# Tile 1 and tile 2 mixed inside the first FFN, later mixers split over two FFNs, and the rows of gate2 held in the fc2 buffers

### What does this kernel compute?

```python
mod = jax.nn.silu(c) @ w_ada + b_ada
shift1, scale1, gate1, shift2, scale2, gate2 = split(mod, 6)
h = rms_norm(x, norm1_pre) * (1.0 + scale1) + shift1
z = h @ w_in
y_a = spatial_gating(z[..., : 2 * D_A], ...)     # gelu, layer norm of v, 128-token chunks
y_b = multiscale_pool(z[..., 2 * D_A:], ...)     # causal windows of 2, 4, 8, 16
mix = concatenate([y_a, y_b]) @ w_out
x = x + gate1 * rms_norm(mix, norm1_post)
h = rms_norm(x, norm2_pre) * (1.0 + scale2) + shift2
f = square(relu(h @ w_fc1)) @ w_fc2              # 1024 -> 4096 -> 1024
x = x + gate2 * rms_norm(f, norm2_post)
```

### What does the change do?

The mixers of tile 1 and tile 2 are both woven into the first FFN (table `FIRST`). From then on a mixer is in two halves: up to the layer norm of v (m = 1, 3 to 7, 9) in steps 9 to 13 of the FFN two tiles ahead (`AHEAD2`), the rest (m = 8, 10, 11) in steps 1, 3 and 4 of the FFN one tile ahead (`AHEAD1`), and norm 2 (m = 13 to 15) in its steps 12 to 15 (`NORM2`). The pooling becomes stage 9, the projection of v stage 7. gate2's first four units are loaded into the fc2 buffers (slots 8 and 9), the last four into `fc1_sb` slots 2 and 3 as soon as the sums of shift2 let those go; its running sum moves from unit to unit. Slabs 0 to 3, fc1 quarter 1 and quarter 2 are issued later, behind waits on those sums. gate2's bias is added by VectorE to one row, in place of two matmuls. VectorE does stages 10 and 11 of tile 0 ahead of the sum of scale2, and tile 1's norm 1 and half of gate2's sum ahead of the first FFN. The third x tile is loaded at the start, and later x tiles are loaded at step 5 instead of 6. The write-back of fc2 slabs to their bf16 copy keeps its number, with other tiles for single slabs (table `WB`). Waits of all engines are moved to match.

```diff
+AHEAD2 = {9: (1,), 10: (3,), 11: (4,), 12: (5,), 13: (6, 9, 7)}
+AHEAD1 = {1: (8,), 3: (10,), 4: (11,)}
+NORM2 = {12: 13, 14: 14, 15: 15}
+FIRST = {0: ((1, 4),), 1: ((1, 5),), 2: ((1, 6), (1, 9), (1, 7)), 4: ((1, 8),), 5: ((1, 10), (1, 11)), 7: ((2, 1),), 8: ((2, 3),),
+         9: ((2, 4),), 10: ((2, 5), (1, 13)), 11: ((2, 6), (2, 9), (2, 7), (1, 14)), 12: ((1, 15),), 13: ((2, 8),), 14: ((2, 10), (2, 11))}
...
+def stages(i, jp, nt):
+    if i == 0:
+        return FIRST.get(jp, ())
+    out = ()
+    if 3 <= i + 1 < nt:
+        out += tuple((i + 1, m) for m in AHEAD1.get(jp, ()))
+    if i + 2 < nt:
+        out += tuple((i + 2, m) for m in AHEAD2.get(jp, ()))
+    if i + 1 < nt and jp in NORM2:
+        out += ((i + 1, NORM2[jp]),)
+    return out
+def begun_by(i, nt):
+    return min(i + 3, nt)
+def mixed_by(i, nt):
+    return 3 if i == 0 else min(i + 2, nt)
...
+        def hx(t):
+            return t if t < 2 else (t - 1) % 2
...
-        def bada_row(gate):
-            if gate == 0:
-                return fc2buf[0:1, 2, :, :].rearrange("p j n -> p (j n)").bitcast(F32)
-            return xb[0:1, 2, 1024:2048]
+        bada_row = tmp[0:1, :, :].rearrange("p a c -> p (a c)")
+        bada_row2 = gp2[0:1, :]
         mrow = pt[0:1, :, 0:256]
...
-            if slot == 8:
-                return xb[:, 2, :]
+            if slot >= 8:
+                return fc2buf[:, 2 * slot - 16:2 * slot - 14, :, :].rearrange("p a j n -> p (a j n)").bitcast(F32)
             return fc1_flat[:, slot * 4096:(slot + 1) * 4096].bitcast(F32)
...
-        PAIR_HOME = ((4, 5, 6, 7), (0, 1, 2, 3), (8, 2, 3, 2))
+        PAIR_HOME = ((4, 5, 6, 7), (0, 1, 2, 3), (8, 9, 2, 3))
...
-            elif j > 0:
-                e.wait_ge(S["d_unit"], (14, 16, 20)[j - 1])
+            elif slot < 8:
+                e.wait_ge(S["d_unit"], 8 + 2 * slot + 2)
...
-            e.dma_start(out=bada_row(0), in_=bada_d[:, 0:1024]).then_inc(S["l_ba0"], 16)
+            e.dma_start(out=bada_row, in_=bada_d[:, 0:1024]).then_inc(S["l_ba0"], 16)
+            e.dma_start(out=bada_row2, in_=bada_d[:, 1024:2048]).then_inc(S["l_ba1"], 16)
...
             sp_x_load(e, 1)
-            e.dma_start(out=gp2[:], in_=n2pb_d[:, :]).then_inc(S["l_g2"], 16)
             for j in range(4):
                 sp_late(e, 2, j)
-            e.wait_ge(S["d_unit"], 18)
-            e.dma_start(out=bada_row(1), in_=bada_d[:, 1024:2048]).then_inc(S["l_ba1"], 16)
+            sp_x_load(e, 2)
+            e.wait_ge(S["d_gb"], 1)
+            e.dma_start(out=gp2[:], in_=n2pb_d[:, :]).then_inc(S["l_g2"], 16)
             for i in range(NT):
                 for jp in range(16):
...
-                    if jp == 6 and i + 2 < NT:
+                    if jp == 5 and i > 0 and i + 2 < NT:
...
-            if G == 2:
-                e.wait_ge(S["p_ada"], NB)
+            if G < 4:
+                e.wait_ge(S["d_unit"], 19 if G < 2 else 21)
             e.dma_start(out=fc2buf[:, G % 4, :, :], in_=slab_rows(fc2_d, G % 16)).then_inc(S["f2p%d" % (G % 4)], 16)
...
-            if c < 3:
-                e.wait_ge(S["p_red"], 1 if c < 2 else 2)
-            else:
-                e.wait_ge(S["d_unit"], 24)
+            e.wait_ge(S["p_red"], 1 if c < 2 else c)
             e.dma_start(out=fc1_sb[:, fc1_home(c), :, :].rearrange("p k n -> p (k n)"),
...
-            e.wait_ge(S["p_ada"], NB - 1)
-            for G in range(2):
-                pool_slab(e, G)
             pool_mix(e, 0, 8)
             pool_fc1(e, 0)
+            pool_slab(e, 0)
+            pool_slab(e, 1)
             pool_fc1(e, 1)
-            pool_slab(e, 2)
-            pool_slab(e, 3)
-            pool_fc1(e, 2)
             for i in range(NT):
                 for jp in range(16):
...
                         pool_slab(e, n + 2)
-                    if n == 3:
+                    elif n == 1:
+                        pool_slab(e, 2)
+                        pool_slab(e, 3)
+                        pool_fc1(e, 2)
+                    if n == 5:
                         pool_fc1(e, 3)
-                    if i + 1 < NT:
-                        pool_mix(e, i + 1, jp)
+                    for t, m in stages(i, jp, NT):
+                        pool_mix(e, t, m)
                 pool_slab(e, 16 * i + 18)
                 pool_slab(e, 16 * i + 19)
...
+        def pe_norm1(e, t):
+            if t == 2:
+                e.wait_ge(S["d_gm"], 8)
+            elif t > 0:
+                e.wait_ge(S["d_gm"], 4 * t)
+            pe_transposes(e, MB, "a_h1", "d_h1", "p_t1", t)
+        def pe_norm2(e, i):
+            if i == 0:
+                e.wait_ge(S["d_gp"], 4)
+            elif i == 1:
+                e.wait_ge(S["a_vg"], 6)
+            else:
+                e.wait_ge(S["a_vg"], 2 * begun_by(i - 1, NT))
+                e.wait_ge(S["d_gm"], 4 * mixed_by(i - 1, NT))
+            pe_transposes(e, n2_banks(i), "a_h2", "d_h2", "p_t2", i)
...
-            acc = unit(v, 0)
+            acc = unit(v, 0 if v < 2 else 7)
...
-                e.wait_ge(S["l_ba1"], 16)
+                e.wait_ge(S["a_vg"], 4)
                 for hf in range(2):
-                    cols = slice(hf * 512, (hf + 1) * 512)
-                    e.matmul(ps[:, MB[hf], :], lhsT=ones[:, :], rhs=acc[:, cols], start=True, stop=False)
-                    ins = e.matmul(ps[:, MB[hf], :], lhsT=ones[0:1, :], rhs=bada_row(1)[:, cols], start=False, stop=True)
+                    ins = e.matmul(ps[:, MB[hf], :], lhsT=ones[:, :], rhs=acc[:, hf * 512:(hf + 1) * 512],
+                                   start=True, stop=True)
             ins.then_inc(S["p_red"], 1)
...
                     if n == 3:
                         pe_late(e, 2)
-                    if n == 4:
-                        e.wait_ge(S["d_gp"], 6)
-                    if i + 1 < NT:
-                        pe_mix(e, i + 1, jp)
+                    for t, m in stages(i, jp, NT):
+                        pe_mix(e, t, m)
...
-            elif m == 6:
+            elif m == 9:
                 for g in range(4):
                     dve_pooling(e, step, i, g)
+            elif m == 7:
...
                 if k == 0:
-                    ins = e.tensor_scalar(out=unit(v, 0), in0=unit(v, 0), scalar1=scv[:, 0:1], scalar2=None, op0=ALU.mult)
-                else:
-                    e.wait_ge(S["d_unit"], 8 * v + k)
-                    ins = e.scalar_tensor_tensor(out=unit(v, 0), in0=unit(v, k), scalar=scv[:, k:k + 1], in1=unit(v, 0),
-                                                 op0=ALU.mult, op1=ALU.add)
-                ins.then_inc(S["d_unit"], 1)
+                    e.tensor_scalar(out=unit(v, 0), in0=unit(v, 0), scalar1=scv[:, 0:1], scalar2=None,
+                                    op0=ALU.mult).then_inc(S["d_unit"], 1)
+                    continue
+                e.wait_ge(S["d_unit"], 8 * v + k)
+                if v == 2 and k == 1:
+                    e.wait_ge(S["d_gb"], 1)
+                e.scalar_tensor_tensor(out=unit(v, 0 if v < 2 else k), in0=unit(v, k), scalar=scv[:, k:k + 1],
+                                       in1=unit(v, 0 if v < 2 else k - 1), op0=ALU.mult, op1=ALU.add).then_inc(S["d_unit"], 1)
+        def dve_gate2_bias(e):
+            e.wait_ge(S["l_ba1"], 16)
+            e.wait_ge(S["d_unit"], 17)
+            e.tensor_tensor(out=unit(2, 0)[0:1, :], in0=unit(2, 0)[0:1, :], in1=bada_row2, op=ALU.add).then_inc(S["d_gb"], 1)
+        def dve_gate2(e):
+            e.wait_ge(S["l_g2"], 16)
+            e.wait_ge(S["p_red"], 3)
+            for hf in range(2):
+                cols = slice(hf * 512, (hf + 1) * 512)
+                e.tensor_tensor(out=gp2[:, cols], in0=ps[:, MB[hf], :], in1=gp2[:, cols], op=ALU.mult).then_inc(S["d_gp"], 1)
...
-            dve_mix(e, step, 0, 6)
+            dve_mix(e, step, 0, 9)
+            dve_mix(e, step, 0, 7)
             for n in range(8, 11):
                 dve_ada(e, n)
             dve_mix(e, step, 0, 8)
             dve_ada(e, 11)
-            dve_late(e, 0, range(8))
             e.wait_ge(S["d_gp"], 4)
             dve_mix(e, step, 0, 10)
             dve_mix(e, step, 0, 11)
-            dve_late(e, 1, range(4))
+            dve_late(e, 0, range(8))
+            dve_mix(e, step, 1, 1)
             dve_mix(e, step, 0, 13)
             dve_mix(e, step, 0, 14)
-            dve_late(e, 1, range(4, 8))
+            dve_late(e, 1, range(8))
             dve_modulation(e, 1)
             e.wait_ge(S["d_mc"], 4)
             dve_mix(e, step, 0, 15)
+            dve_mix(e, step, 1, 3)
+            dve_late(e, 2, range(1))
+            dve_gate2_bias(e)
+            dve_late(e, 2, range(1, 4))
             for i in range(NT):
                 for jp in range(16):
-                    if i + 1 < NT and (jp > 1 or i == 0):
-                        dve_mix(e, step, i + 1, jp)
-                    if i == 0 and jp == 2:
-                        dve_late(e, 2, range(8))
+                    for t, m in stages(i, jp, NT):
```

(146 more changed lines are left out.)

39 lines of the change are left out of this document (17 added, 22 removed).

### Where does the old version spend its time?

How to read it: one execution, slowest core, us unless ns; L and a number is a source line. 1 busy time by engine, 2 the same in 40 slices (tenths; PEclk the granted TensorE clock), 3 DMA queues, 4 the chain that set the end, 5 groups by cost and what they waited for, 6 DMA issues and landing times.

```text
span 1383.8 us, 26778 instructions; the slowest of 8 cores (1374.2 to 1383.8 us)
## 1 busy us (share of the span) xinstructions
PE 1289.6 (93%) x8738; PEld 859.2 (62%) x8882; DVE 715.0 (52%) x1909; ACT 514.3 (37%) x1123; POOL 357.9 (26%) x360
## 2 busy tenths in 40 slices
PE   5893479999999999999999999999999999999996
PEld 1462246666767676766667676767676766767674
DVE  1357323646546564646474655556465646455421
ACT  0111212535344343425253534434352535353321
POOL 1010113443333323222222222232222222222231
PEclk9885668999999999999999999999999999999998
DMA  9999985899979686644445453535354443544353
GB/s 224 292 282 236 203 168 77 142 174 150 190 153 197 129 196 147 189 123 142 148 122 165 126 153 122 168 108 164 118 173 126 140 153 120 157 135 121 118 176 105
DMA packets 89755, 219.03 MB, mean 158 GB/s; under 512 B 5906, under 2 KB 6162, under 8 KB 85780
## 3 DMA queue, kind: packets, MB, share of 16 engines
q1 hardware_dynamic: 72180, 174.16, 41.2%
q0 software_dynamic: 17440, 43.16, 21.5%
HBM read 235.29 MB, written 25.17 MB: 188 GB/s over the span
## 4 chain that ended last, share of the span: by engine, by line
PE 90%; DMA 4%; DVE 3%; issue 2%; ACT 0%; SPq 0%; DVEq 0%; POOL 0%; ACTq 0%; POOLq 0%
PE ps L593 32%; PE ps L472 31%; PE ps L452 8%; PE ps L426 4%; PE ps L416 4%; PE ps L432 4%; DMA fc_sb<-wada 2%; PE ps L401 2%; PE ps L494 1%; DMA fc_sb<-wadb 1%; PE ps L488 1%; DVE fc_sb L905 1%; DMA fc2buf<-w_fc 1%; PE ps L440 1%; DVE xb L905 1%
## 5 line engine op out<-in xcount | busy, mean ns | idle before, releaser
L593 PE MATMUL ps<-hP,fc_sb 128*128 128x256 bf16 x4096 | 489.9, 275 | 4.2 <-ACT hP L618 4.2
L379 POOL TENSOR_TENSOR hid<-rl 128x512 bf16<-128x512 f32 x256 | 273.6, 1069 | 794.2 <-ACT rl L708 788.7
L472 PE MATMUL ps<-fc2buf,hid 128*128 128x512 bf16 x1936 | 468.3, 381 | 7.2 <-POOL hid L379 0.8
L593 PEld LDWEIGHTS ps<-hP,fc_sb 128*128 128x128 bf16 x4096 | 402.3, 99 | 92.3 <-issue 7.0
L472 PEld LDWEIGHTS ps<-fc2buf,hid 128*128 128x128 bf16 x2048 | 200.5, 98 | 194.0 <-issue 9.3
L708 ACT ACTIVATE rl<-ps 128x512 f32<-128x512 f32 x256 | 153.5, 600 | 389.3 <-PE ps L593 386.5
L452 PE MATMUL ps<-w_out_sb,yT 128*128 128x512 bf16 x496 | 118.3, 388 | 8.4 <-DVE tmp L860 7.4
L618 ACT ACTIVATE hP<-ps,mc 128x128 bf16<-128x128 bf16 x256 | 92.9, 467 | 60.8 <-PE ps L401 51.2
L452 PEld LDWEIGHTS ps<-w_out_sb,yT 128*128 128x128 bf16 x512 | 50.7, 99 | 70.9 <-issue 14.3
L673 ACT ACTIVATE junk<-ps 128x512 bf16<-128x512 f32 x64 | 38.2, 597 | 145.4 <-PE ps L452 145.4
L757 DVE TENSOR_SCALAR hP<-ps,mc 128x128 bf16<-128x128 bf16 x256 | 67.5, 336 | 44.1 <-PE ps L401 43.0
(11 more groups left out here) (95 smaller groups left out, 1007.5 us busy)
## 6 DMA issues: line engine op xcount, KB each, us to landing
fc2buf<-fc2s SPq DMA_DIRECT2D x200, 512.0 KB, 4.4
fc2buf<-w_fc POOLq DMA_DIRECT2D x56, 512.0 KB, 8.0
xb<-x SPq DMA_DIRECT2D x16, 1024.0 KB, 8.0
out<-xb SPq DMA_DIRECT2D x32, 512.0 KB, 6.5
fc_sb<-wada SPq DMA_DIRECT2D x12, 1024.0 KB, 38.0
fc_sb<-wadb SPq DMA_DIRECT2D x11, 1024.0 KB, 21.9
fc_sb<-w_fc POOLq DMA_DIRECT2D x4, 2048.0 KB, 24.7
fc2s<-fc2buf SPq DMA_DIRECT2D x16, 512.0 KB, 7.5
```

Of the source, the lines that this page charges most:

```text
L379: e.tensor_tensor(out=hid[:, jp % 3, :], in0=rl[:, jp % 2, :], in1=rl[:, jp % 2, :], op=ALU.mult).then_inc(S["g_hid"], 1)
L472: ins = e.matmul(ps[:, 2 * s + hf, :], lhsT=hid[:, jp % 3, jj * T + s * 128:jj * T + (s + 1) * 128], rhs=fc2buf[:, sl, jj, hf * 512:(hf + ...
L593: ins = e.matmul(ps[:, FB[jp % 2], jj * T:(jj + 1) * T], lhsT=fc1_sb[:, fc1_home(jp // 4), k, (j % 8) * 128:(j % 8 + 1) * 128], rhs=h2T[:, ...
```

### What were the times without the change?

| what | value |
|---|---|
| time, three runs | 1423.93 us median (1384.97, 1423.93, 1616.77) |
| the profiled execution, its time | 1385.53 us |
| its span (slowest core; the others 1374.2 to 1383.6) | 1383.8 us |
| TensorE matmuls, busy | 1289.6 us (93%) |
| VectorE / ScalarE / GpSimd busy | 715.0 / 514.3 / 357.9 us |
| mean granted TensorE clock, slowest core | 0.954 |
| share of TensorE in the chain that ended last | 90% |
| DMA moved | 219.03 MB, mean 158 GB/s |

### What was predicted before the run?

TensorE was taken as the bound, so only the start could shorten: 31 us off, 3 us and 2 us added back, net 26 us from 1385 us, giving 1359 us, range 1342 to 1386 us.

### What happened to the run time?

New time over old: 1.0891, so slower.

| | before | after |
|---|---|---|
| time, median of the runs | 1404.59 us (1384.97 to 1616.77, 4 runs) | 1530.32 us (1499.93 to 1631.48, 4 runs) |
| profiled execution, time / span | 1385.53 / 1383.8 us | 1499.93 / 1498.3 us |
| TensorE matmuls, busy | 1289.6 us (93%) | 1328.8 us (89%) |
| VectorE, busy | 715.0 us (52%) | 688.5 us (46%) |
| share of TensorE / VectorE in the chain that ended last | 90% / 3% | 55% / 20% |

The kernel became slower. The ratio after to before is 1.0891, with a 95% interval of 1.0625 to 1.1157; it leaves out the runs in which a die was disturbed, which the medians and ranges hold, and so rests on two runs of the change, 1499.93 and 1517.06 us (the faster alone gives 1.083). The forecast was 1359 us.

The account below looks back on a forecast made before the run.

Parts of the forecast that it names:

- TensorE is the bound in the steady part, and that part can't get shorter: Steady part after the first FFN starts: TensorE busy 79.48 of 80 us, bf16 matmuls unchanged, so only the start can shorten.
- The strongest way to no gain: Steps 13 to 15: VectorE 2 us late for norm 2's transposes in each of 14 tiles, 28 us back, about 1387 us.
- slower by over 2%: Whole kernel: chance 0.09 of this outcome, against 0.44 for faster by over 2% and 0.47 for within 2%.
- The wait of 24.3 us for gate2: Start, step 3: TensorE's wait for gate2's last row blocks goes, since they land earlier in the slabs' buffers; 24.3 us off.
- the two pairs of bias matmuls: Start: these matmuls on TensorE go, 4.1 us off.
- the 3 us put down for the clock: Start: about 3 us off, since a step's fc1 took 3.59 us behind the gate2 wait and 2.27 us before it.
- forecast saving of 31 us: Start: 24.3 us for the gate2 wait, 4.1 us for bias matmuls and about 3 us for the clock.
- 3 for the order on VectorE: Before the first FFN: scale2's sum behind tile 0's output stages, tile 1's norm ahead of norm 2; later start, 3 us added.
- 2 for new waits: Start: TensorE may now wait for the first slab and tile 1's transposes; 2 us added.

### Why was the prediction wrong?

The main cause of the slowdown is the new place of two stages on VectorE, which works through its program in order: norm 2's row scaling now stands behind the pooling and the layer norm of the next tile, and the spatial gating behind the end of the FFN before. From the second FFN on, TensorE had two new waits in almost every FFN, 13 for norm 2's scaled rows (`hbf`, 2.5 us each in the mean) and 13 for the output projection's input (`yT`, 3.3 us each). Behind 21 of these 26 waits, 16 matmuls took 4.7 to 5.3 us in place of 3.62 us, since the granted clock had fallen (means of 0.69 and 0.67 in the two stretches looked at). Together this is 75.5 us of waiting and about 35 us of low clock. With the second half of a mixer started two steps later, the kernel took 1435.35 us; with norm 2's scaling ahead of the pooling, 1439.56 us; with both, 1389.19 us, against 1499.93 us of the change in its profiled execution and 1385.53 us before. Both moves together bring a tile from 83.94 us to 75.29 us, against 75.22 us in the kernel before.

Point by point:

1. *TensorE is the bound in the steady part, and that part can't get shorter.* True, but the prediction then took it as unable to get longer. It counted work (VectorE busy 44 of 80 us) and not the order of work. VectorE became less busy with the change (688.5 against 715.0 us in a longer span), and TensorE waited for it all the same, 8.7 us in each tile with the low clock behind the waits. This is the step that failed.

2. *The strongest way to no gain: VectorE late by 2 us at norm 2's transposes, 28 us in 14 tiles.* The place was right, and the waits alone were near it, 32.8 us in 13 FFNs. What the sum left out is the low clock behind 11 of them, 18.3 us more, and the move that removed both gave 60.4 us, twice the 28 us. The prediction also let this case end near 1387 us and gave slower by over 2% a chance of 0.09, though the order of the stages in the diff could have told it: pooling, about 9 us, and the layer norm, about 5 us, stand ahead of norm 2's scaling in VectorE's program.

3. *The wait for `yT` was not foreseen.* Stage 8 went to step 1 of an FFN. There VectorE is still ending the FFN before: in one tile of the trace from 860.15 to 869.2 us, and only then does it form what GpSimd needs for `yT`, while TensorE waits from 869.8 to 873.07 us. With the three stages two steps later, 65.4 us came back. The prediction had no term for this wait, which is the larger half of the loss.

4. *The wait of 24.3 us for gate2 and the two pairs of bias matmuls go.* They did. TensorE takes gate2 without a wait:

```profile
172.42 2.27 PE L648 MATMUL ps<-hP,fc_sb 128*128 128x256 bf16 x16
...
176.62 2.27 PE L577 MATMUL ps<-fc_sb,ones_sb 128*128 128x512 f32 x4
178.72 2.28 PE L648 MATMUL ps<-hP,fc_sb 128*128 128x256 bf16 x16
```

The columns are start, duration and instruction of TensorE. Here 2.1 us stand where 24.3 us of waiting and 8.0 us of matmuls stood before. The fc1 step behind them takes 2.28 us, where it took 3.59 us, so the low clock behind the wait went too; of the 3 us put down for the clock, this row shows 1.3 us. So the forecast saving of 31 us was there: 24.3 + 5.9 + 1.3 = 31.5 us.

5. *Against this, 5 us are given back (3 for the order on VectorE, 2 for new waits).* This term was mis-sized. The first FFN began at 147.99 us, against 143.13 us, which is 4.9 us; putting VectorE's old order back shortened the way from the first output projection to the first FFN by 3.6 us on the slowest core, so the 3 us for the order were about right. The 2 us for new waits were not: in the first two FFNs TensorE's new waits, without that for `hbf` in the second, add up to 19.4 us, and behind the two longest another 3.0 us go to the low clock (3.57 us in place of 2.27 us, 3.62 us in place of 1.91 us). That makes 4.9 + 19.4 + 3.0 = 27.3 us in place of 5; what ate the last 4 to 5 us is not attributed. The two longest waits:

```profile
224.17 3.57 PE L526 MATMUL ps<-fc2buf,hid 128*128 128x512 bf16 x8 [7.16 <-DMA fc2buf<-w_fc]
227.53 4.74 PE L462 MATMUL ps<-hP,w_in_sb 128*128 128x256 bf16 x32
...
251.93 1.01 PE L428 MATMUL ps<-ident_sb,hbf 128*128 128x128 bf16 x8 [5.31 <-DVE hbf L947]
252.74 3.62 PE L648 MATMUL ps<-hP,fc_sb 128*128 128x256 bf16 x16
```

The second is the mistake of the steady part once more: in the first FFN's table, too, norm 2's row scaling stands behind the next tile's pooling and layer norm. The first is for a slab, and the DMA engines had been left without work earlier. The stretches of the change, then those of the kernel before (start:end, length, busy us of the five engines, granted clock; DMA share and GB/s are the last two):

```profile
120.00:150.00 30.00, 10.97 (x58) 10.06 (x59) 22.88 (x43) 5.08 (x10) 0.60 (x1) 0.50 0.62 126
...
210.00:230.00 20.00, 12.75 (x75) 7.85 (x74) 2.71 (x10) 4.85 (x11) 4.33 (x5) 0.65 1.02 165
```

```profile
120.00:150.00 30.00, 12.28 (x75) 10.40 (x76) 15.72 (x31) 6.95 (x14) 3.83 (x6) 0.54 1.01 188
...
210.00:230.00 20.00, 19.82 (x119) 12.61 (x120) 7.93 (x27) 5.81 (x13) 6.29 (x7) 0.81 0.42 62
```

From 120 to 150 us the change moves 126 GB/s, the kernel before 188 GB/s: the slabs wait until gate2's rows in their buffers have been summed, and fc1 quarters 1 and 2 stand behind slabs in GpSimd's program. From 210 to 230 us the DMA share is 1.02 in the change, where it had been 0.42, and the slabs land 21.5 us after their issue (median of 145 to 225 us), against 7.8 us in the kernel before. That this backlog, and not another load or order, is what makes TensorE wait 7.16 us was read from the traces; no run tested it alone.

A balance at the end of the second FFN: the change is there at 354.40 us, the kernel before at 338.70 us. It has done the first half of one mixer more, which is worth 11.33 us (a whole mixer is 75.15 - 55.52 = 19.63 us by the last FFN, which has none; the second half with norm 2 is 63.82 - 55.52 = 8.30 us by the FFN before it with both moves made). Of the remaining 4.4 us, 3.8 are the first of the steady waits for `hbf` with its low clock. So the start gained nothing by then, and with both moves made the time is that of before (ratio 1.0021).

### What carries over to other kernels?

Where an engine is 99% busy and fed by another that is half busy, a new order of stages is to be costed by dependence and not by load: for each stage that the bound engine needs, add up what stands ahead of it in the feeding engine's program at that moment, above all work that belongs to another tile. A wait of TensorE can cost more than its own length; here 75.5 us of waiting brought about 35 us of low clock with them. And when a buffer is lent to let one load come early, look at what the loads that are pushed back, and all that stands behind them in the same program, do to the DMA engines meanwhile.

### What did the runs show that was not expected?

Short waits were enough to lower TensorE's clock, but not every time. In the kernel with the second half moved, a wait of 2.37 us lay behind matmuls at the full clock, and the next 5.5 us ran at a mean of 0.69 (16 matmuls in 5.13 us). Seven of the 13 waits of this kind in that kernel left the clock at full. The same is seen in the change, where a wait of 2.35 us was followed by matmuls at full speed:

```profile
517.68 0.61 PE L428 MATMUL ps<-ident_sb,hbf 128*128 128x128 bf16 x8 [2.35 <-DVE hbf L947]
518.12 3.62 PE L526 MATMUL ps<-fc2buf,hid 128*128 128x512 bf16 x16
```

Nor does the length of the wait alone decide it. In the kernel with both moves, the fc1 step behind a wait of 2.14 us took 3.52 us in place of 1.91 us, and the fc2 step behind a longer one took its usual 1.89 us:

```profile
172.19 3.52 PE L648 MATMUL ps<-hP,fc_sb 128*128 128x256 bf16 x16 [2.14 <-DMA fc_sb<-w_fc]
...
193.67 1.89 PE L526 MATMUL ps<-fc2buf,hid 128*128 128x512 bf16 x8 [2.87 <-DMA fc2buf<-w_fc]
```

What does decide it was not tested. A loss by the low clock is thus to be taken as a share of the waits, here 21 of 26 in the change, 6 of 13 with the second half moved and 6 of 13 with norm 2 moved.

The clock of the start also differs between cores in the same stage. From 150 to 170 us of one execution of the change, four cores had a granted clock of 0.79 or 0.80 (TensorE busy for 18.7 to 19.1 of the 20 us) and four had 1.00 (busy for 19.1 to 19.3 us). The four at 0.80 are the ones that ended last, with spans of 1494.2 to 1498.3 us against 1487.1 to 1492.6 us. In the kernel before, the two cores at 0.81 from 210 to 230 us have spans of 1383.8 and 1383.6 us, and the six at 1.00 have 1374.2 to 1375.7 us. So the slowest core, which is the metric, was each time one that ran the start at the lower clock; what picks those cores was not tested.
